# Masking the sample's values on VectorE, one-element activations ahead of ScalarE's table changes, and a new order of five queues

**Profiler page.** How to read it: one execution, slowest core, us unless ns; L and a number is a source line. 1 busy time by engine, 2 the same in 40 slices (tenths; PEclk the granted TensorE clock), 3 DMA queues, 4 the chain that set the end, 5 groups by cost and what they waited for, 6 DMA issues and landing times.

```text
span 1068.6 us, 17345 instructions; the slowest of 8 cores (1062.4 to 1068.6 us)
## 1 busy us (share of the span) xinstructions
PE 967.1 (91%) x5188; PEld 473.7 (44%) x5188; DVE 682.2 (64%) x1087; ACT 345.8 (32%) x652; POOL 325.3 (30%) x266
## 2 busy tenths in 40 slices
PE   5888878768888986899999999999999999899997
PEld 2443433335344442344445445454454464444543
DVE  0388797987766667788854344565443343787875
ACT  1557356444747563222111111111111101233322
POOL 5535553145532042032244001322013000243444
PEclk9999999999999999899999999999999999999999
DMA  9826765666533165375666101633014000233343
GB/s 288 272 65 158 197 187 155 137 177 174 135 130 93 41 196 151 85 187 159 168 186 202 48 1 32 205 117 121 1 52 132 1 1 10 55 104 100 101 112 105
DMA packets 103291, 129.31 MB, mean 121 GB/s; under 512 B 66336, under 2 KB 71840, under 8 KB 103200
## 3 DMA queue, kind: packets, MB, share of 16 engines
q1 hardware_dynamic: 67296, 119.27, 38.1%
q10 hardware_dynamic: 35904, 8.92, 4.6%
HBM read 94.87 MB, written 17.83 MB: 105 GB/s over the span
## 4 chain that ended last, share of the span: by engine, by line
PE 68%; DVE 11%; DMA 7%; issue 7%; ACT 3%; POOL 3%; DVEq 1%; SPq 0%; ACTq 0%; POOLq 0%
PE psb L1633 15%; PE psb L1646 14%; PE psb L1664 14%; PE psb L700 6%; PE psb L1685 5%; PE psb L1610 5%; PE psb L691 4%; DMA stage<-wd 2%; PE psb L1691 1%; DMA R<-wl 1%; DVE SQ L1236 1%; DMA stage<-wu 1%; DVE LF L1179 1%; DMA nsa_s<-R 1%; PE psb L775 1%
## 5 line engine op out<-in xcount | busy, mean ns | idle before, releaser
L1633 PE MATMUL psb<-hT,wgs 128*128 128x512 bf16 (+2 forms) x880 | 179.7, 347 | 2.9 <-ACT sgt L1762 2.9
L1664 PE MATMUL psb<-wds,actb 128*128 128x512 bf16 x748 | 178.8, 380 | 3.7 <-DVE actb L1879 2.0
L1646 PE MATMUL psb<-hT,wus 128*128 128x512 bf16 (+2 forms) x880 | 179.7, 347 | 0.0
L1879 DVE TENSOR_TENSOR actb<-sgt,psb 128x512 bf16<-128x512 f32 (+2 forms) x110 | 66.7, 607 | 168.9 <-PE psb L1646 156.8
L1890 DVE TENSOR_TENSOR R<-psb,R 128x512 f32<-128x512 f32 x204 | 137.6, 689 | 45.8 <-PE psb L1664 37.3
L1762 ACT ACTIVATE sgt<-psb 128x512 f32<-128x512 f32 (+2 forms) x110 | 58.5, 531 | 327.6 <-PE psb L1633 312.9
L1633 PEld LDWEIGHTS psb<-hT,wgs 128*128 128x128 bf16 x880 | 85.8, 98 | 85.3 <-issue 3.8
L1646 PEld LDWEIGHTS psb<-hT,wus 128*128 128x128 bf16 x880 | 86.1, 98 | 76.1 <-issue 0.3
L1945 POOL TENSOR_TENSOR rs<-t2a,cm 128x1 f32<-128x1 f32 x34 | 43.9, 1291 | 243.9 <-DVE t2a L1820 243.9
L1664 PEld LDWEIGHTS psb<-wds,actb 128*128 128x128 bf16 x748 | 73.0, 98 | 86.1 <-issue 5.3
L700 PE MATMUL psb<-R 128*128 128x512 bf16 x384 | 90.2, 379 | 7.3 <-DVE EB L1235 7.3
(11 more groups left out here) (179 smaller groups left out, 1298.0 us busy)
## 6 DMA issues: line engine op xcount, KB each, us to landing
stage<-wl SPq DMA_DIRECT2D x23, 512.0 KB, 5.1
stage<-wd SPq DMA_DIRECT2D x22, 512.0 KB, 5.3
stage<-wg SPq DMA_DIRECT2D x20, 512.0 KB, 4.9
stage<-wu SPq DMA_DIRECT2D x20, 512.0 KB, 5.4
xsl<-xp SPq DMA_DIRECT2D x16, 512.0 KB, 4.6
yp<-R SPq DMA_DIRECT2D x16, 512.0 KB, 3.0
stage<-xT SPq DMA_DIRECT2D x10, 512.0 KB, 5.6
R<-wl SPq DMA_DIRECT2D x9, 512.0 KB, 8.6
```

The costliest lines, as they stand in the source:

```text
L1633: r = e.matmul(ps[B_G][:, 0:n], lhsT=wgs[G % 2][:, k, hs(c)], rhs=hT[:, k, t0:t0 + n], start=(k == 0), stop=(k == 7))
L1646: r = e.matmul(ps[bank][:, 0:n], lhsT=wus[G % 2][:, k, hs(c)], rhs=hT[:, k, t0:t0 + n], start=(k == 0), stop=(k == 7))
L1664: r = e.matmul(ps[B_D[q]][:], lhsT=actb[(G * NB + b) % 2][:, c, hs(t - BTILES[b][0])], rhs=wds[G % 2][:, c, half(q)], start=(c == 0), stop ...
L1879: e.tensor_tensor(out=actb[(G * NB + b) % 2][:, c, 0:n], in0=sgt[m % 2][:, 0:n], in1=ps[u_bank(G, m)][:, 0:n], op=ALU.mult).then_inc(s["ac ...
```

**Timings so far.**

| | before |
|---|---|
| time, median of 3 (us) | 1069.57 |
| profiled execution: time / span of its slowest core (us) | 1070.13 / 1068.6 |
| TensorE (PE) busy (us) | 967.1 |
| VectorE (DVE) busy (us) | 682.2 |
| ScalarE (ACT) busy (us) | 345.8 |
| GpSimd (POOL) busy (us) | 325.3 |
| PE / DVE / ACT / POOL busy from 50 to 200 us | 123.3 / 124.3 / 86.2 / 65.8 |
| PE / DVE / ACT / POOL busy from 250 to 400 us | 132.9 / 107.1 / 90.5 / 51.1 |
| PE busy from 400 to 1068 us | 640.1 |
| TensorE clock granted, of full speed, mean of the slowest core | 0.984 |

**Reference program.**

```python
f = lb + (1.0 - lb) * jax.nn.sigmoid(fa)
o_a, s_a_new = gated_recurrence(silu(qa), 1.0 - f, ia, log(f), s_a)
o_a = o_a * rsqrt(mean(o_a**2) + eps) * a_norm_g;  o_a = o_a * silu(ga)
qr, kr = rope(qb), rope(kb) * 128**-0.5
o_b, s_b_new = gated_recurrence(qr, kr, vb, log_decay, s_b)
o_b = layer_norm_per_head(o_b) * b_norm_g + b_norm_b;  o_b = o_b * silu(gb)
h = layer_norm(DN_ALPHA * x + concat(o_a, o_b) @ w_out)
h = layer_norm(DN_ALPHA * h + (silu(h @ w_gate) * (h @ w_up)) @ w_down)
y = h + sigmoid(h @ w_ple_gate + b) * (p @ w_ple_proj)
```

**Modification.** The masking instructions go from GpSimd's queue to VectorE's, and there may stand in either order. On ScalarE an activation of one element with the function set's function is queued ahead of the first instruction that needs another table set. All numbers of the five orders are new; the core of them is shown.

```diff
     "act": { "B": {
-            "g": (14.799, 14.99, 15.661, 15.913),
-            "copy": (18.009, 22.77, 25.628, 25.843),
-            "root": (24.41, 25.02, 28.36, 30.939),
+            "g": (15.849, 16.24, 17.511, 17.713),
+            "copy": (18.959, 22.32, 25.978, 26.243),
+            "root": (23.16, 25.97, 29.56, 30.389),
...
     "dve": (ONCE)
+        ("vm", "A", 0, 0): 24.15, ("vm", "A", 0, 1): 24.2, ("vm", "A", 1, 0): 27.4,
...
     "pool": (ONCE)
-        ("in", "A", 0): 24.031, ("vm", "A", 0, 0): 27, ("vm", "A", 0, 1): 30.5, ("load", 25): 27.875, ("load", 26): 28.75,
+        ("in", "A", 0): 26.105, ("load", 25): 27.875, ("load", 26): 28.75, ("in", "A", 1): 28.312, ("load", 27): 34.5,
...
-PAIRS = {"A": (24.05, 28.55, 33.1, 36.3, 41.45, 44.2, 49.75, 56.3), "B": (86, 88.05, 92.35, 94.2, 99.8, 102, 108.35, 110.15)}
+PAIRS = {"A": (25.55, 28.4, 33.75, 36, 41.15, 44.2, 49.65, 56.2), "B": (86, 88.55, 92.45, 94.4, 102, 103.9, 108, 110.4)}
...
+            def tables_for(func):
+
+                if functions[0] != func:
+                    if functions[1]:
+                        e.wait_ge(s["warm"], functions[1])
+                    e.activation(out=warm, in_=tc("ones")[:, 0:1], func=func).then_inc(s["warm"], 1)
+                    functions[0], functions[1] = func, functions[1] + 1
...
             def silu_g(j, idx):
+                tables_for(AF.Silu)
                 prod_wait((j, "g", idx))
...
             def ln_f(j, h):
+                tables_for(AF.Ln)
                 n = 4 * j + h
                 e.wait_ge(s["ea"], EV[j, "f", h][1])
...
             def root(w):
 
+                tables_for(AF.Ln)
                 n = MSN[w]
...
@@ VectorE
+            def sample_values(p, i, jj):
+                first = (p, i) not in seen
+                seen.add((p, i))
+                if i == 0 and first:
+                    if p == "B":
+                        e.wait_ge(s["rot"], ROT[4, "q", "s"] + 1)
+                    sem, cnt = EV[0 if p == "A" else 4, "v", "s"]
+                    e.wait_ge(s[sem], cnt)
+                if i and first:
+                    if p == "A":
+                        e.wait_ge(s["pe_kv"], KVN["skv", p, i - 1, 1] + 1)
+                    else:
+                        e.wait_ge(s["pe_sc"], SCN["skv", p, i - 1, 1] + 1)
+                e.tensor_scalar(out=vm[p][:, jj, :], in0=vS[:], scalar1=tc("ind")[:, 2 * i + jj:2 * i + jj + 1], scalar2=None,
+                                op0=ALU.mult).then_inc(s["vm"], 1)
@@ GpSimd
-            def sample_values(p, i, jj):
-                if (i, jj) == (0, 0):
...
```

More of the change, by code:

```diff
@@ L80 @@
     "d_x0 d_x1 d_gbc d_bbc d_bpg d_p0 d_y0 d_t0 d_t1 "
-    "pe_wo r1 st mv t2 rs2 lnc lnr hb pe_g pe_u sg act pe_dn radd gsc bsc "
+    "pe_wo r1 st mv t2 rs2 warm lnc lnr hb pe_g pe_u sg act pe_dn radd gsc bsc "
     "pTb pe_gt pe_pp bp0 bp gsig gmul y cm").split()
@@ L297 @@
             "v": (11.983, 13.042, 14.012, 15.015),
-            "sc": (18.337, 18.892, 19.386, 20.352),
-            "kv": (20.853, 21.374, 22.692, 23.02),
-            "o": (21.805, 24.227, 25.029, 25.425),
+            "sc": (18.537, 18.542, 19.736, 20.602),
+            "kv": (20.703, 21.574, 22.592, 23.47),
+            "o": (21.455, 24.227, 25.029, 25.775),
         },
@@ L306 @@
             "g": (12.091, 13.011, 14.002, 14.909),
[L307 to L311, removed]
+            "kv": (14.387, 15.737, 17.234, 19.895),
+            "sc": (15.991, 17.484, 18.566, 20.99),
+            "o": (19.896, 23.262, 26.641, 27.501),
+            "ctr": (21.808, 24.992, 27.803, 27.836),
+            "ms": (23.3, 25.698, 28.022, 28.473),
         },
@@ L315 @@
         "A": {
[L316 to L322, removed]
+            "f": (0.127, 0.449, 0.586, 3.973),
+            "q": (4.132, 4.155, 5.136, 6.526),
+            "g": (9.244, 10.78, 11.171, 12.381),
+            "sq": (20.43, 21.354, 26.163, 26.442),
+            "ln": (11.407, 11.739, 13.34, 13.991),
+            "ex": (11.803, 13.469, 14.399, 15.963),
+            "root": (27.627,),
         },
         "B": {
-            "k": (2.057, 4.187, 4.294, 6.797),
-            "q": (8.532, 9.052, 10.332, 12.794),
-            "g": (14.799, 14.99, 15.661, 15.913),
-            "kv": (15.078, 16.529, 17.487, 17.87),
-            "copy": (18.009, 22.77, 25.628, 25.843),
-            "sq": (21.287, 23.916, 25.884, 27.351),
-            "root": (24.41, 25.02, 28.36, 30.939),
+            "k": (2.057, 3.187, 5.344, 7.047),
+            "q": (7.182, 8.102, 11.782, 12.994),
+            "g": (15.849, 16.24, 17.511, 17.713),
+            "kv": (16.778, 17.379, 17.737, 19.22),
+            "copy": (18.959, 22.32, 25.978, 26.243),
+            "sq": (22.237, 23.816, 26.984, 27.801),
+            "root": (23.16, 25.97, 29.56, 30.389),
         },
@@ L335 @@
         "A": {
[L336 to L342, removed]
+            "v": (12.857, 14.146, 15.238, 15.677),
+            "scan": (11.809, 11.88, 14.439, 16.164),
+            "qk": (12.85, 14.609, 17.134, 17.434),
+            "sc": (18.448, 18.819, 19.628, 20.335),
+            "kv": (21.041, 21.529, 22.388, 23.538),
+            "gate": (22.857, 24.905, 26.105, 27.524),
+            "norm": (30.607, 35.311, 35.95, 38.169),
         },
         "B": {
[L345 to L350, removed]
+            "v": (0.329, 1.613, 2.899, 3.981),
+            "k": (4.485, 5.301, 6.413, 8.875),
+            "q": (9.604, 10.871, 12.223, 12.608),
+            "kv": (9.051, 12.895, 13.851, 18.746),
+            "sc": (16.114, 17.058, 17.507, 20.292),
+            "norm": (25.163, 25.869, 28.635, 31.575),
         },
@@ L355 @@
     "pe": {
[3 rows of a table removed]
[3 rows of a table added]
     },
     "act": {
-        ("f", 0, "s"): 3.45, ("q", 0, "s"): 6.3, ("g", 0, "s"): 12.6, ("lns",): 15.25, ("exps",): 18.8, ("sqs", "A"): 57.95,
-        ("roots", "A"): 60.05, ("k", 4, "s"): 71.05, ("q", 4, "s"): 75.6, ("g", 4, "s"): 80.57, ("sqs", "B"): 115.55,
-        ("roots", "B"): 117,
+        ("f", 0, "s"): 1.05, ("q", 0, "s"): 8.75, ("g", 0, "s"): 12.7, ("lns",): 14.35, ("exps",): 19.35, ("sqs", "A"): 57.6,
+        ("roots", "A"): 59.55, ("k", 4, "s"): 69.35, ("q", 4, "s"): 79.5, ("g", 4, "s"): 84.62, ("sqs", "B"): 115.85,
@@ L364 @@
+        ("roots", "B"): 118.3,
     },
     "dve": {
-        ("v", 0, "s"): 16.62, ("scans",): 17, ("qks",): 20.15, ("v", 4, "s"): 69.15, ("k", 4, "s"): 74.55, ("q", 4, "s"): 76.55,
-        ("ssc", "A"): 20.95, ("sintra", "A"): 23.55, ("ssc", "B"): 81.4, ("sintra", "B"): 83.8, ("norms", "A"): 60.65,
-        ("smu", "B"): 112.15, ("norms", "B"): 118.45,
[11 rows of a table added]
     },
     "sp": {
-        ("turn", 0, 0): 27.5, ("turn", 0, 1): 30, ("turn", 1, 0): 39, ("turn", 1, 1): 41, ("turn", 2, 0): 61, ("turn", 2, 1): 62,
@@ L372 @@
[L372 to L380, removed]
[6 rows of a table removed]
-        ("load", 41): 69.5, ("load", 42): 73, ("load", 43): 74, ("load", 44): 75, ("load", 45): 76, ("load", 46): 77,
@@ L388 @@
-        ("load", 47): 79, ("load", 48): 80, ("css",): 81, ("cs", 0): 83, ("nsa",): 89, ("s0in", "B", 0): 88.5,
-        ("s0in", "B", 1): 94.5, ("ahead", 0): 91, ("ahead", 1): 92, ("ahead", 2): 92.5, ("ahead", 3): 97, ("eps",): 98.75,
-        ("ahead", 4): 98.625, ("ahead", 5): 99, ("ahead", 6): 100, ("ahead", 7): 101, ("ahead", 8): 102, ("ahead", 9): 103.5,
[4 rows of a table removed]
-        ("ahead", 13): 133, ("ahead", 14): 134, ("ahead", 15): 135, ("first",): 136, ("nsb",): 137,
+        ("turn", 0, 0): 26.5, ("turn", 0, 1): 30, ("turn", 1, 0): 39, ("turn", 1, 1): 44.531, ("turn", 2, 0): 61,
@@ new lines @@
+        ("turn", 2, 1): 62, ("turn", 3, 0): 78, ("turn", 3, 1): 83.5, ("turn", 4, 0): 86.5, ("turn", 4, 1): 94.383,
+        ("turn", 5, 0): 114.062, ("turn", 5, 1): 114.125, ("turn", 6, 0): 126.625, ("turn", 6, 1): 126.875, ("turn", 7, 0): 131.1,
+        ("turn", 7, 1): 133.5, ("turns", "A"): 30.75, ("turns", "B"): 102.562, ("out", 0, 0): 38.625, ("out", 0, 1): 46,
+        ("out", 0, 2): 47, ("out", 0, 3): 53.75, ("out", 1, 0): 63, ("out", 1, 1): 65.156, ("out", 1, 2): 70.75,
+        ("out", 1, 3): 72.5, ("out", 2, 0): 83.25, ("out", 2, 1): 85, ("out", 2, 2): 86, ("out", 2, 3): 86.25, ("out", 3, 0): 104,
@@ new lines @@
+        ("out", 3, 1): 108, ("out", 3, 2): 109, ("out", 3, 3): 109.438, ("load", 0): 0, ("load", 1): 1, ("load", 2): 2,
+        ("load", 3): 3, ("load", 4): 4, ("load", 5): 5, ("load", 6): 6, ("load", 7): 7, ("load", 8): 8, ("load", 9): 9,
+        ("load", 10): 10, ("load", 11): 11, ("load", 12): 12, ("load", 13): 13, ("load", 14): 14, ("load", 15): 15,
+        ("load", 16): 16, ("load", 17): 17, ("load", 18): 17.25, ("load", 19): 19.5, ("load", 20): 21.5, ("load", 21): 22,
[6 rows of a table added]
+        ("load", 39): 63.75, ("load", 40): 64.312, ("s0out", "A", 7): 72, ("load", 41): 64.594, ("load", 42): 73,
@@ new lines @@
```

(43 more changed lines are left out.)

**After the run.** Change in run time: -0.9%.

The kernel after takes 0.991 of the time of the kernel before, 95% interval 0.9889 to 0.9932: worked out from the 1069.54 us of before, 1059.9 us (1057.7 to 1062.3). In 12 of its 21 executions the cores of one or both dies held a mean granted clock near 0.955 instead of 0.98, so the median of all 21 is 1073.08 us; the ratio leaves those 12 out but still holds two (1066.40 and 1071.72 us) in which cores stood near 0.95, and the other seven have a median of 1057.81 us.

What follows compares the result with a forecast made beforehand. The prediction took the mixer to be bound by short waits between in-order queues, VectorE's above all, and TensorE to be nearly full after 400 us. Sum: 1069.6 - 4 + 3 - 3 - 2 = 1063.6 us, range 1055 to 1072.

Steps and rivals of the forecast that it cites:

- Half of the 7.9 us of masks on the chain, 4 us: Mixer: GpSimd's mask pairs stood twice on the chain of waits, 4.01 and 3.91 us; removing them counted as 4 us saved.
- 32 masks on VectorE, 3 us added: Mixer, VectorE's queue: 32 masks cost at most 15.6 us, a fifth of it seen by TensorE, 3 us added.
- The rival named in the prediction: VectorE's in-order queue: over half the masks' 15.6 us reaches TensorE, weight transfers take the chain's gain; 1075 us, slower 0.21.
- Six table loads fewer and the rest hidden, 3 us: ScalarE, pass B: six loads of 1.283 us saved, further ones hidden behind waits; 3 us counted as saved.
- New order, 2 us: Mixer, 50 to 400 us: new places suit the freed GpSimd; 2 us saved of 58 us TensorE idle time.
- After 400 us nothing there changes: After 400 us: TensorE is busy for 640.1 of 668 us, and nothing there was expected to change.

**Why the prediction was right, and which of its steps missed.**

**The main cause.** The gain of 9.6 us (1069.5 times 0.009) comes from the new order and the masks on VectorE together; neither has it alone. With the new order and the masks back on GpSimd the kernel took 0.9978 of the time before; with the masks on VectorE in the old order it took 1.0076; with both, 0.991. Within the new order two pieces can each be taken back and cost most of the gain: the masks on VectorE are worth 7.3 us (0.9978 less 0.991), and one transfer's place in SyncE's queue 7.6 us (with the last transposition of keys put back ahead of four weight loads, and so ahead of a state store that they wait for, the kernel took 0.9981). The first is earned in the mixer, where the last product of keys and masked values comes at 337.1 us instead of 345.2; the second in the changeover, which takes 95.0 us instead of 104.1.

**The forecast of 1063.6 us, range 1055 to 1072.** The measured 1059.9 us lies in it, and the direction was right. The gain was 9.6 us where 6.0 were forecast. That the total came out near is partly luck: the terms were worth something else than the sum said, and they depend on each other, which a sum can't hold.

**Half of the 7.9 us of masks on the chain, 4 us: mis-sized.** TensorE had waited 1.0 us for masks in the kernel before, so only half of what stood on the chain was counted. In the new order the masks on GpSimd cost TensorE 14.5 us in six waits on core 7 (9.5 to 12.4 us on the others): in one of these waits a pair takes 3.1 us behind a cast that had waited 4.05 us for its transfer. Moving the masks to VectorE was worth 7.3 us there, net of their cost on VectorE, where the prediction had 4 less 3 us. The wait that a row shows for an instruction is what it costs while the other waits stand; here it was more once they had changed. Better places for the masks in GpSimd's queue weren't looked for, so 7.3 us is what the move is worth against these places.

**32 masks on VectorE, 3 us added: holds as a bound, fell as a place.** The bound of 15.6 us was worked out from a cast of 0.487 us; they took 12.5 us. On core 7 TensorE waited for none of them directly, and 5.4 us of them stand in its chain of waits, as they hold up what VectorE does next. With the masks on VectorE and the one-element activations in the old order, TensorE waited 8.2 us for three of them and the kernel became 0.76% slower. The rival named in the prediction, masks whose turn in VectorE's queue reaches TensorE, with 1075 us, is thus real, though not by weight transfers, which the chain doesn't hold at the changeover of that kernel: it measured 1.0076, some 1077.7 us, and the new order keeps it away.

**Six table loads fewer and the rest hidden, 3 us: the count was near, and no worth of the hiding could be measured.** Before, 31 loads stood in the first 400 us, after it 26. Taking away the one-element activations left 0.9911 against 0.991, with intervals of some 2 us to either side. What the five fewer loads bring by themselves wasn't tried. On the Trainium skill's page "ScalarE: Activation LUTs", section "What ACT_TABLE_LOAD costs", a switch costs 1283 ns for the load and some 1380 ns of drain. The load agrees with the 1283 ns of every row. The drain does not show: in the kernel before (core 7) ScalarE went without a wait from one activation through a load to the next:

```profile
384.68 0.60 ACT L919 ACTIVATE SG<-psb 128x512 f32<-128x512 f32 x1
385.31 1.28 ACT L1029 ACT_TABLE_LOAD   x1
386.61 0.60 ACT L1029 ACTIVATE rs<-psb 128x512 f32<-128x512 f32 x1
```

By the measurement a switch costs 1.3 us here.

**New order, 2 us: the step that missed most.** With the masks left on GpSimd the new order and the activations brought 2.4 us (0.9978), near the forecast; but with the masks on VectorE the old order took 1.0076 and the new one 0.991, 17.8 us apart. The prediction added the order's worth to that of the masks as if each stood alone. The prediction read the order as a set of small adjustments to the freed GpSimd, and did not look at which transfer now stood ahead of which. The chain of the kernel before already showed, right behind the transposition of the last keys at 370.01 us, weight transfers of 5.95, 3.95, 12.29 and 5.46 us between 371 and 407 us, and its waits a 5.4 us one of TensorE for a residual; the diff moved the last key transposition from 131.2 to 133.5, past the first two up-projection loads at 132 and 133. Yet these rows alone would have misled too: with the transposition moved by itself in the kernel before, and the chain free of weight transfers, the kernel took 0.9994, no difference.

**"After 400 us nothing there changes": missed.** The changeover reaches to 452 us before and 430 us after (first gate product, core 7) and gave 10.3 us. From the first to the last gate product the new order then takes 585.3 us, the old one 582.1: 3.2 us are given back. All four kernels with the new order have 585.3 to 586.2 us here and all four with the old one 581.9 to 582.2, so it belongs to the order. It isn't that more is left to do: on core 7 the output projection has 161 products behind the first gate product in both kernels. But in the kernel after, the first product with the up-projection weights waits for a residual:

```profile
434.92 2.71 PE L1675 MATMUL psb<-hT,wus 128*128 128x512 bf16 x8 [2.65 <-DVE R L1833]
```

Between the first gate product and the end of the output projection TensorE has this one wait, of 2.6 to 2.7 us, on all eight cores of all four kernels with the new order, and none on any core of the four with the old one. That is most of the 3.2 us. On core 7 the mean granted clock was also 0.98 in this stretch instead of 1.00 (0.83 from 430 to 440 us, around the wait), and the same 369 products took 81.1 us of busy time instead of 79.2; that doesn't hold for every core with the wait.

**What stays open.** Which places of the new order, besides the one transfer, make the rest of the difference, and how the 7.6 us divide between the transposition and the store behind it. Neither was isolated.

**What to carry to other kernels.**

In a kernel of in-order queues, look for cheap instructions that stand behind something unrelated and late: here a 0.57 us root behind casts, behind weight loads, behind a state store, behind a transposition that waited for keys. Follow such a stall across all queues, not only the engine that shows it. And judge a move to another engine together with its places in the new queue: with the masks on VectorE the kernel took 7.3 us less in one order, and in the other it took 8.1 us more (1.0076, with the one-element activations); parts of a reordering do not add up.

**What the runs showed of the hardware.**

The same masking instruction, 128x512 in bf16, took 1.56 us on GpSimd and 0.35 us on VectorE (medians), a factor of 4.5. On VectorE some took three times as long. The timeline of the kernel after (core 7) shows when:

```profile
255.73 2.53 POOL L236 CAST wgs<-stage 128x1024 bf16<-128x1024 f32 x2
...
256.24 1.12 DVE L1358 TENSOR_SCALAR SQ<-vS,tabs 128x512 bf16<-128x512 bf16 x1
...
261.35 1.17 POOL L236 CAST wgs<-stage 128x1024 bf16<-128x1024 f32 x1 [3.09 <-DMA stage<-wg]
...
261.54 1.13 DVE L1358 TENSOR_SCALAR SQ<-vS,tabs 128x512 bf16<-128x512 bf16 x1
...
263.25 0.34 DVE L1358 TENSOR_SCALAR SQ<-vS,tabs 128x512 bf16<-128x512 bf16 x1
```

The two masks that start while GpSimd casts take 1.12 and 1.13 us and the one on its own 0.34 us; the second ends at 262.67 us, 0.15 us after the cast that ended at 262.52 us. The Trainium skill's page "SBUF — State Buffer" states that VectorE in its faster modes and GpSimd share a pair of ports as an exclusive lock, and that the later one waits for the whole instruction of the other. The rows agree in that the masks beside a cast took three times as long. They don't show a wait for the whole cast with the whole mask behind it: between the end of the cast and that of the mask lie 0.15 us, less than the 0.34 us of a mask on its own.
